# The own tokens' columns in two halves over all partitions, and another order of VectorE's work in the first feed-forward

## What was changed

- The attention's output units are no longer split: `WHOLE` begins with them. Each is used as it landed by `own_out`, two matmuls of 64 tokens, the first 512 output columns on partitions 0 to 63 and the other 512 on partitions 64 to 127, all in one bank. The unit's place is free when it is used.
- The residual of the own tokens is laid out the same way: ScalarE moves its first half of columns to the lower partitions. `own_boundary` works on one array of 128 x 512; the sums of squares of the two halves are added by one matmul with a matrix `both` (`fold_stat`).
- The last feed-forward's down units use `own_out` too; its result isn't folded. The gains of the last boundary are spread before the last down units and not between them. The output leaves in two halves, one from the sync engine's queue and one from ScalarE's.
- In the first feed-forward VectorE makes the second pair's sums of weights two slots later, `hidden(5)` after three of the six leading slots, and the low parts of slots 8 to 12 later (`LATE_SUMS`).

```diff
@@ -78,6 +78,7 @@
 LEAD = 6
+LATE_SUMS = {2: (), 3: (), 4: (8,), 5: (9, 10), 6: (11, 12)}
 HK = KT // 2
@@ -152,7 +153,7 @@
 LO = slice(0, CHUNK)
-WHOLE = range(B_F[OWN_FFN], B_END)
+WHOLE = range(B_W + W_OUT, B_END)
@@ -313,8 +319,8 @@
                 mix.enter_context(nc.sbuf_tensor("use_room", [P, 3, D], F32))
-                at_hi = sb("at_hi", [P, KT, TQ], F32R, mix)
-                at_lo = sb("at_lo", [P, KT, TQ], F32R, mix)
+                at_own = sb("at_own", [P, KT, CHUNK], F32, mix)
+                mix.enter_context(nc.sbuf_tensor("at_room", [P, 3, KT * CHUNK], F32))
                 tail_hi = sb("tail_hi", [P, TAIL - RING, UNIT], F32R, mix)
@@ -680,11 +683,8 @@
                 load_unit(u, stream[u - B_M])
-            for h in range(2):
-
-                sp.wait_ge(x_ready, QUARTERS * (len(POST) - 1) + QUARTERS // 2 * (h + 1))
-                cols = slice(h * WIDE, (h + 1) * WIDE)
-                sp.dma_start(out_d[:, cols], xt[OWN, cols]).then_inc(out_sent, 16)
+            sp.wait_ge(x_ready, QUARTERS * OWN_P + 2)
+            sp.dma_start(out_d[:, 0:WIDE], xt[LO, OWN_COLS]).then_inc(out_sent, 16)
             sp.wait_ge(out_sent, 16 * 2)
@@ -713,14 +714,13 @@
             for g in range(KV):
-                pool.memset(b_k[g][0][HD:P, :], 0.0).then_inc(b_zero, 1)
-                pool.wait_ge(b_zero, 2 * g + 1)
-                pool.memset(b_k[g][1][0:HD, :], 0.0).then_inc(b_zero, 1)
-                pool.wait_ge(b_zero, 2 * g + 2)
-
-            pool.memset(at_hi[:, :, 0:CHUNK].bitcast(F32), 0.0).then_inc(halo_zero, 1)
-            pool.wait_ge(halo_zero, 1)
-            pool.memset(at_lo[:, :, 0:CHUNK].bitcast(F32), 0.0).then_inc(halo_zero, 1)
+                pool.memset(b_k[g][0][HD:P, :], 0.0).then_inc(region_zero, 1)
+                pool.wait_ge(region_zero, 2 * g + 3)
+                pool.memset(b_k[g][1][0:HD, :], 0.0).then_inc(region_zero, 1)
+                pool.wait_ge(region_zero, 2 * g + 4)
+
+            for half in WHERE:
+                pool.tensor_tensor(both[:, half], ident[:, LO], ident[:, OWN], ALU.add).then_inc(region_zero, 1)
@@ -1096,46 +1096,29 @@
-                for h in range(2):
-                    act.wait_ge(gain_spread, 2 * p + h + 1)
+                for h in range(2 if p < OWN_P else 1):
+                    act.wait_ge(gain_spread, p + OWN_P + 1 if p >= OWN_P else 2 * p + h + 1)
                     act.activation((tb, tc)[h][:, :], ps[:, GAIN_BANK[h], :], ACT.Copy)
-
-            def y_square(p, h, src, own):
-                act.activation(sq[own, h, :], src, ACT.Square, accum_out=y_ss[own, p, h:h + 1]).then_inc(y_sq, 1)
...
                 factor = 4.0 if HALVES[p] else 1.0
-                last = p == len(POST) - 1
-                own = OWN if last else slice(0, P)
                 for h in range(2):
...
                         act.wait_ge(unit_used, NEXT[p])
-                    if last:
-                        keep_lo(h, h, WIDE)
-                    else:
-                        y_square(p, h, ps[:, h, :], own)
-                if last:
-                    for h in range(2):
-                        act.wait_ge(y_folded, h + 1)
-                        y_square(p, h, fold[h][own, :], own)
+                    act.activation(sq[:, h, :], ps[:, h, :], ACT.Square, accum_out=y_ss[:, p, h:h + 1]).then_inc(y_sq, 1)
                 act.wait_ge(y_sq, 2 * p + 2)
                 act.wait_ge(y_part_ready, p + 1)
-                act.activation(t_root[own, 2 * p:2 * p + 1], y_ss[own, p, 1:2], ACT.Sqrt, bias=y_part[own, p:p + 1],
+                act.activation(t_root[:, 2 * p:2 * p + 1], y_ss[:, p, 1:2], ACT.Sqrt, bias=y_part[:, p:p + 1],
                                scale=factor / D).then_inc(t_root_ready, 1)
-                if p == len(POST) - 1:
-                    return
                 held = NEXT[p] - HELD_ACT[p]
...
                     g = gain_col(*PRE[p], k)
-                    to, toks = xs_hi[:, k, :], slice(0, TQ)
-                    if p == BEFORE[OWN_FFN]:
-                        to, toks = x_own[:, k, :], OWN
-                    act.activation(to, xs_turned(k)[:, toks], ACT.Copy,
+                    act.activation(xs_hi[:, k, :], xs_turned(k), ACT.Copy,
                                    scale=consts[:, g:g + 1]).then_inc(xs_hi_ready, 1)
@@ -1147,6 +1130,29 @@
                 act.activation(t_root[:, 2 * p + 1:2 * p + 2], t_ss[:, p:p + 1], ACT.Sqrt, bias=eps[:, 0:1],
+                               scale=1.0 / D).then_inc(t_root_ready, 1)
+
+            def own_boundary(p):
+
+                n, factor = p - OWN_P, 4.0 if HALVES[p] else 1.0
+                act.wait_ge(unit_used, NEXT[p])
+                act.activation(sq[:, n, :], ps[:, 0, :], ACT.Square, accum_out=y_ss[:, p, 0:1]).then_inc(y_sq, 1)
+                act.wait_ge(stat_folded, 2 * n + 1)
+                act.activation(t_root[:, 2 * p:2 * p + 1], ps[:, STAT_OWN, 2 * n:2 * n + 1], ACT.Sqrt,
+                               bias=eps[:, HALVES[p]:HALVES[p] + 1], scale=factor / D).then_inc(t_root_ready, 1)
+                if n:
+                    act.wait_ge(x_ready, QUARTERS * OWN_P + 2)
+                    act.dma_start(out_d[:, OWN_COLS], xt[OWN, OWN_COLS]).then_inc(out_sent, 16)
+                    return
+                act.wait_ge(x_turned, QUARTERS * p + 1)
+                for k in range(KT):
+                    g = gain_col(*PRE[p], k)
+                    act.activation(x_own[:, k, :], ps[:, XT_BANK[k % 4], WHERE[k // 4]], ACT.Copy,
+                                   scale=consts[:, g:g + 1]).then_inc(xs_hi_ready, 1)
+                act.wait_ge(x_ready, QUARTERS * p + 1)
+                act.activation(sq[:, 1, :], xt[:, OWN_COLS], ACT.Square, accum_out=t_ss[:, p:p + 1]).then_inc(t_sq, 1)
+                act.wait_ge(stat_folded, 2)
+                act.activation(t_root[:, 2 * p + 1:2 * p + 2], ps[:, STAT_OWN, 1:2], ACT.Sqrt, bias=eps[:, 0:1],
                                scale=1.0 / D).then_inc(t_root_ready, 1)
@@ -1195,8 +1201,8 @@
                         act.activation(gate_b15[:, 1:2], ones[:, 0:1], ACT.Sqrt)
-                        if f == OWN_FFN:
-                            keep_gain(BEFORE[f] + 1)
+                    if f == OWN_FFN and u == round_at(f, NC - 1) - 1:
+                        keep_gain(BEFORE[f] + 1)
                     if f != OWN_FFN and u == round_at(f, NC - 2) + 2:
@@ -1234,9 +1240,9 @@
                 act.wait_ge(po_ready, g + 1)
-                act.activation(at_hi[:, 4 * g:4 * g + 4, OWN],
+                act.activation(at_own[:, 4 * g:4 * g + 4, :],
                                ps[:, PO_BANK[g], 0:4 * CHUNK].rearrange("p (a b) -> p a b", a=4),
-                               ACT.Copy).then_inc(att_hi, 1)
+                               ACT.Copy).then_inc(att_kept, 1)
@@ -1246,9 +1252,12 @@
                     split_after(ub + u)
+                    if u == W_Q + 2:
+
+                        act.activation(xt[LO, OWN_COLS], xt[OWN, 0:WIDE], ACT.Copy).then_inc(x_moved, 1)
                     if u == W_Q:
-                        act.wait_ge(window_landed, 16)
+                        act.wait_ge(small_landed, 3 * 16)
                         act.activation(mask_hi[:, :], window_mask[:, :], ACT.Copy).then_inc(mask_ready, 1)
@@ -1474,7 +1483,9 @@
             def slot_split_lo(s):
-                if (s + 1) % PRODUCTS == 0 and s + 1 < SLOTS:
+                if s == PRODUCTS + 1:
+                    add_weights(1)
+                if (s + 1) % PRODUCTS == 0 and PRODUCTS < s + 1 < SLOTS:
                     add_weights((s + 1) // PRODUCTS)
@@ -1580,11 +1591,13 @@
                     slot_split_lo(s)
-                hidden(5)
+                    if s == 2:
+                        hidden(5)
                 for s in range(SLOTS):
...
                         after_product(*divmod(s - 1, PRODUCTS))
-                    slot_split_lo(s + LEAD)
+                    for v in LATE_SUMS.get(s, (s + LEAD,)):
+                        slot_split_lo(v)
                     for n in range(*HIDDEN_IN.get(s - SLOTS, (0, 0))):
@@ -1808,62 +1821,53 @@
-            def inverse(n, own=slice(0, P)):
+            def inverse(n):
                 dve.wait_ge(t_root_ready, n + 1)
-                dve.reciprocal(t_rs[own, n:n + 1], t_root[own, n:n + 1]).then_inc(t_rs_ready, 1)
+                dve.reciprocal(t_rs[:, n:n + 1], t_root[:, n:n + 1]).then_inc(t_rs_ready, 1)
...
-                if p == len(POST) - 1:
-                    dve.wait_ge(y_folded, h + 1)
-                    own, src = OWN, fold[h][OWN, :]
-                else:
-                    dve.wait_ge(y_sq, 2 * p + h + 1)
-                    own, src = slice(0, P), ps[:, h, :]
-                gained_y = (tb, tc)[h][own, :]
-                dve.tensor_tensor(gained_y, src, gained_y, ALU.mult).then_inc(y_gained, 1)
-
-            def add_quarter(p, q, own=slice(0, P)):
+                dve.wait_ge(y_sq, 2 * p + h + 1)
+                gained_y = (tb, tc)[h]
```

(181 more changed lines are left out.)

## The computation

```python
def reference(x, ...):                      # x: 1 x 512 x 1024 float32
    for i in range(2):
        g = norm_g[i]
        f1 = swiglu(rmsnorm(x, g[0]), ffn_w_gate[i, 0], ffn_w_up[i, 0], ffn_w_down[i, 0])
        x = x + 0.5 * rmsnorm(f1, g[1])
        hm = rmsnorm(x, g[2])
        y = mlstm_mixer(hm, ...) if i == 0 else swa_mixer(hm, ...)
        x = x + rmsnorm(y, g[3])
        f2 = swiglu(rmsnorm(x, g[4]), ffn_w_gate[i, 1], ffn_w_up[i, 1], ffn_w_down[i, 1])
        x = x + 0.5 * rmsnorm(f2, g[5])
    return x

def swiglu(h, w_gate, w_up, w_down):
    return (jax.nn.silu(h @ w_gate) * (h @ w_up)) @ w_down
```

## Where the time went without the edit

| | |
|---|---|
| median of 3 executions | 824.11 us (823.1 to 868.93) |
| the profiled execution | 821.44 us |
| its span, slowest core | 819.7 us (cores 815.0 to 819.7) |
| TensorE busy (PE) | 784.5 us, 96% |
| VectorE busy (DVE) | 600.8 us, 73% |
| ScalarE busy (ACT) | 467.9 us, 57% |
| DMA, whole span | 168.47 MB, 206 GB/s |
| chain that ended last, by engine | PE 83%, DVE 7%, DMA 4%, ACT 3% |

### Profiler output for the unedited kernel

One profiled execution on the slowest core, in us unless ns is written; L12 is line 12 of the kernel. 1 busy time (PEld: TensorE's weight loads), 2 busy tenths in 40 slices (PEclk: granted clock), 3 DMA queues, 4 the chain that ended last, 5 costly groups with the idle time before them and its releaser, 6 DMA issues.

```text
span 819.7 us, 11652 instructions; the slowest of 8 cores (815.0 to 819.7 us)
## 1 busy us (share of the span) xinstructions
PE 784.5 (96%) x4369; PEld 645.0 (79%) x4369; DVE 600.8 (73%) x908; ACT 467.9 (57%) x708; POOL 4.0 (0%) x20
## 2 busy tenths in 40 slices
PE   6999899999999999999999989999999999899984
PEld 5878899999998888898788867888888888773321
DVE  4699999999998223249688778999789997763112
ACT  5554555555575232245653758888788888854213
POOL 0000000000000000000000000000000000000000
PEclk9999999999999999999999999999999999999998
DMA  7612332333333433323754989999999999998994
GB/s 212 181 52 77 101 106 104 105 103 103 105 125 105 125 96 97 97 78 107 218 194 154 290 267 308 315 343 307 345 315 340 329 333 341 324 341 275 326 339 140
DMA packets 50138, 168.47 MB, mean 206 GB/s; under 512 B 5362, under 2 KB 8730, under 8 KB 50082
## 3 DMA queue, kind: packets, MB, share of 16 engines
q1 hardware_dynamic: 50082, 167.73, 63.2%
HBM read 167.44 MB, written 0.26 MB: 205 GB/s over the span
## 4 chain that ended last, share of the span: by engine, by line
PE 83%; DVE 7%; DMA 4%; ACT 3%; issue 2%; SPq 0%; DVEq 0%; ACTq 0%
PE ps L2018 71%; PE ps L2024 6%; DMA spare<-stream 2%; DMA raw<-stream 2%; PE ps L2247 1%; ACT w_hi L759 1%; PE ps L2447 1%; DVE w_lo L1311 1%; DVE xn L1428 1%; DVE xt L1830 1%; DVE oc_lo L1457 1%; PE ps L2403 1%; DMA consts<-consts_in 1%; ACT m_v L957 0%; DVE ta L1415 0%
## 5 line engine op out<-in xcount | busy, mean ns | idle before, releaser
L1311 DVE TENSOR_TENSOR w_lo<-raw,w_hi 128x1024 fp32r<-128x1024 f32 (+1 forms) x77 | 91.2, 1195 | 64.5 <-ACT w_hi L759 64.3
L2018 PE MATMUL ps<-oc_hi,w_hi 128*128 128x256 f32 x448 | 127.8, 285 | 3.3 <-DVE sums L1500 1.9
L2018 PE MATMUL ps<-oc_lo,w_hi 128*128 128x256 f32 x448 | 127.5, 285 | 0.0
L2018 PE MATMUL ps<-oc_hi,w_lo 128*128 128x256 f32 x448 | 127.4, 284 | 0.0
L759 ACT ACTIVATE w_hi<-raw 128x1024 fp32r<-128x1024 f32 (+1 forms) x77 | 78.6, 1032 | 66.0 <-PE ps L2018 55.3
L2018 PEld LDWEIGHTS ps<-oc_hi,w_hi 128*128 128x128 f32 x448 | 86.7, 194 | 4.1 <-DVE w_lo L1487 2.8
L2018 PEld LDWEIGHTS ps<-oc_hi,w_lo 128*128 128x128 f32 x448 | 86.8, 194 | 0.0
L2018 PEld LDWEIGHTS ps<-oc_lo,w_hi 128*128 128x128 f32 x448 | 86.7, 193 | 0.0
L2018 PE MATMUL ps<-w_hi,xs_hi 128*128 128x512 f32 (+1 forms) x180 | 72.3, 402 | 3.9 <-DVE xs_lo L1870 2.1
L2018 PE MATMUL ps<-h_hi,w_hi 128*128 128x512 f32 (+1 forms) x198 | 72.6, 366 | 0.0
L2018 PE MATMUL ps<-h_hi,w_lo 128*128 128x512 f32 (+1 forms) x198 | 72.4, 366 | 0.0
(11 more groups left out here) (347 smaller groups left out, 1736.5 us busy)
## 6 DMA issues: line engine op xcount, KB each, us to landing
raw<-stream SPq DMA_DIRECT2D x61, 512.0 KB, 9.1
deep_mix<-stream SPq DMA_DIRECT2D x50, 512.0 KB, 13.8
raw<-gate_up SPq DMA_DIRECT2D x41, 512.0 KB, 4.7
deep_x<-stream SPq DMA_DIRECT2D x36, 512.0 KB, 14.1
deep_x_hi<-stream SPq DMA_DIRECT2D x33, 512.0 KB, 16.2
deep_x_lo<-stream SPq DMA_DIRECT2D x33, 512.0 KB, 16.3
deep_gain<-stream SPq DMA_DIRECT2D x18, 512.0 KB, 14.2
spare<-stream SPq DMA_DIRECT2D x18, 512.0 KB, 14.9
```

The lines of the kernel that those rows point to most:

```text
L1311: dve.tensor_tensor(lo[:, at, cols], src[:, cols], hi[:, at, cols].bitcast(F32), ALU.subtract).then_inc(lo_split, 1)
L2018: ins = pe.matmul(dst, lhs, rhs, start=start and n == 0, stop=stop and n == 2)
```

## Forecast, written ahead of the run

The prediction took the kernel's end to be bound by its weight transfers. Its terms, 3.0 + 2.2 + 5.8 = 11.0 us less, gave 813.0 us, 8 times in 10 between 808.5 and 818.0 us.

## Timing with the edit

Faster: a run takes 1.1% less time than it did.

| | before | after |
|---|---|---|
| median | 823.15 us | 814.09 us |
| the profiled execution | 821.44 us | 812.83 us |
| its span, slowest core | 819.7 us | 811.1 us |
| span, median of the 8 cores | 817.3 us | 808.8 us |
| TensorE busy | 784.5 us | 780.1 us |

The ratio is 0.9891 (95% interval 0.9876 to 0.9905), that is 9.0 us less (7.8 to 10.2).

The account below looks back on a forecast made before the run.

Parts of the forecast that it names:

- The first feed-forward, 3.0 us: From 80 to 90 us, two thirds of 3.1 us idle and 1.7 us of lowered clock should go: 3.0 us less.
- The attention's output, 3.5 us of TensorE counted as 2.2 us of transfers: Eight unsplit output units save TensorE about 3.5 us, freeing places earlier; the transfers' gap at 740 to 745 us gives 2.2.
- The work behind the last landing, 5.8 us: Tail after 806.35 us: gains spread ahead, units used singly, one fold by matmul; last addition at 811.3 us, not 817.1.
- The way to the slower side: VectorE falls behind after 100 us and held output units starve transfers, 4 us each: about 826 us; over 2% slower 0.02.

Follow-up runs that it names:

- the first timing: The changed kernel first timed beside the kernel before, chip not recorded: 814.09 us against 823.15 us, ratio 0.9891.
- the repetitions on two chips: Later runs of the changed kernel and its variants, each beside the kernel before on the same chip; the changed kernel unaltered took 819.52 us, ratio 0.9935.

## Afterwards

### Why the prediction's time was met, and which of its steps were not

**The time and its cause.** 813.0 us were forecast and 814.09 us measured, with 11.0 us as the gain and 9.0 us (7.8 to 10.2) found; the kernel before took 824.11 us when the forecast was made and 823.15 us beside the changed one, which hides half of the 2.0 us. The main cause is that the second half of the kernel is bound by its weight transfers, 87 MB a core from 540 us on at a DMA share of 1.00. What gained is the work behind the last landing of weights, 11.2 us before and 6.7 us after, and that this landing came 3.8 us earlier in the two traces (805.9 and 802.1 us; all are medians of the cores). That transfers and not TensorE set the end was shown by two runs: 8.2 us of empty matmuls put into the last feed-forward cost nothing (818.27 us against 819.52 us), and 1.05 MB less to load took 3.6 us off.

**Where luck had a part.** Two of the three terms were too high, the first by about 2 us and the last by 1.3 us, and the last landing came earlier by something that no term held. And the time was met in the first timing only: the same kernel took 819.52 us on another chip, outside the forecast's 808.5 to 818.0 us, with a gain of 5.4 us. The forecast had no term for how fast the transfers run.

**The first feed-forward, 3.0 us: the step that failed.** The prediction took an idle time of 3.1 us and 1.7 us of lowered clock from one core, and held that two thirds of both would go as 2.6 us of weight sums leave VectorE's full stretch. The idle time was on all eight cores (TensorE busy 6.8 to 7.0 of 10 us from 80 to 90 us), but the granted clock fell on the profiled core alone, 0.93 and 0.90 against 1.00 on the seven others. And the sums did not leave a full stretch, they moved within one: VectorE stayed busy 9.7 and 9.9 of 10 us, and TensorE idled 2.3 us, 1.6 of them ten microseconds later. Shortly behind that stage, at the first of the mLSTM's key units, the cores were ahead by 0.3 us in the median and 0.8 us in the mean. Even the profiled core, ahead by 2.0 us, gave it back in the mLSTM stage: it came to that unit at 404.35 us against 406.34, and to the spread of the gains behind the stage at 491.53 us against 491.62. In between TensorE waited 1.28 us for VectorE (`m_sc`, which stood behind the low part of a unit for whose landing ScalarE had waited 1.64 us), and the clock fell:

```profile
470.00:475.00 5.00, 3.14 (x17) 2.42 (x17) 3.99 (x10) 3.87 (x11) 0.00 (x0) 0.94 0.96 263
...
475.00:480.00 5.00, 4.61 (x34) 4.05 (x34) 1.62 (x4) 2.05 (x10) 0.00 (x0) 0.71 1.02 363
```

(busy 3.14 of 5 us, then a granted clock of 0.71, as part of the window was at the lower level, 1.2 GHz; before, it was busy 4.49 and at 1.00). With the new order alone the kernel gained 1.1 us, from 2.6 less to 0.3 more. The term was about 2 us too high. By its own figures two thirds of 3.1 and 1.7 us are 3.2 us and not 3.0.

The Trainium skill, TensorE: Matmul & The Clock Gate, Part 1: The HAM clock gate, describes a clock that is lowered after the array has idled and raised once it has been busy again. The trace agrees here in that 0.71 follows idle time, but an idle time alone didn't decide it in the first feed-forward: eight cores idled 3 us and one lost its clock.

**The attention's output, 3.5 us of TensorE counted as 2.2 us of transfers: right in kind.** The prediction held that unsplit output units save TensorE 3.5 us, that this only frees places earlier, and that what it buys is the gap in the transfers near 740 us. Four units went from 5.71 to 3.61 us, and the profiled core used its first unit of the last feed-forward at 736.42 us and not at 739.61 us. The hole (the time that the transfers lack of a full share from 730 to 750 us) went from 1.5 to 3.7 us on the eight cores (median 2.7) to at most 0.6 us (median 0.3). That TensorE's time was not the gain fits the run with the last stage changed alone: with the old attention and the old order in the first feed-forward the kernel was only 0.5 us slower than with the whole change on the same chip. But the hole was taken as a fixed property of the kernel. In the repetitions on two chips, where 327 GB/s were moved and not 331, kernels with the old attention had no hole to close, so this term was about zero, and the whole change gave 5.4 us (3.5 to 7.2) and 819.5 us. The 8.2 us of empty matmuls ahead of the last feed-forward reopened the hole (share 0.12 at 740 to 745 us) and cost 4.5 us against the same matmuls inside the last feed-forward, on the same chip.

The saved time of TensorE did not all arrive: within the attention it now waits longer for VectorE (on the profiled core 3.4 us for `b_p` where it was 1.9 us), and on five of the eight cores the clock fell to the lower level for a part of the window from 720 to 725 us; in the kernel before it stayed at 1.00 there on all eight. Core 1 of the changed kernel, and the waits of the profiled core:

```profile
720.00:725.00 5.00, 3.84 (x14) 1.66 (x16) 1.03 (x3) 0.98 (x2) 0.00 (x0) 0.67 1.02 356
...
PE ps L2556 <- DVE b_p L1963: 3.4, 2, 2.3
```

The share of the transfers stays at 1.02 in that window, so the lowered clock cost nothing at the end.

**Why the last landing came earlier by more than the hole.** Of the 3.8 us, 2.4 are the hole. At 700 us 33.2 MB were left to load after and 33.6 MB before (core medians; 33.4 and 33.5 MB in the mean), worth 0.6 to 1.3 us, of which the small lead out of the first feed-forward can be a part; and from 750 to 800 us the transfers ran at 332 GB/s after and 329 before, worth 0.4 us, for which no cause was found. These links were read from the traces; no run isolates them where the transfers are as fast.

**The work behind the last landing, 5.8 us: right in kind, and mis-sized.** The prediction let the last weights land near 806.7 us and counted 4.6 us from there to the last addition, which made 811.3 us in place of 817.1 us. On that core the last pair of units but one had landed by 806.2 us, and the last unit of the last pair landed at 808.7 us, so the old tail to the addition was 8.4 us and not 10.4. The new one is 3.6 us (804.4 to 808.0 us), shorter than forecast, and the output behind it took 3.1 us where it took 2.6. From the last landing to the end of the span the core went from 11.0 to 6.7 us; over the cores the median is 4.5 us less. With the last stage changed alone the gain was 5.2 us (2.9 to 7.4) and 4.9 us (3.1 to 6.8).

**The way to the slower side.** VectorE didn't fall behind further, and output units held until use didn't starve the transfers: their share from 720 to 735 us is 0.98 to 1.02 on the eight cores.

The Trainium skill, HBM Reference, Specifications (TRN2), gives about 358 GB/s as a core's share of the memory's bandwidth where the two cores of a domain both stream. Here all eight stream, and the traces show 325 to 332 GB/s from 580 to 700 us at a DMA share of 1.00, below the page's share. By the page's figure the 87 MB would take an estimated 243 us; at the 327 GB/s of the repetitions it is an estimated 266 us.

### What to carry to other kernels

Look first for the stretch in which the DMA share is 1.00 up to the last landing: in this kernel only fewer bytes, a hole closed, or less work behind the last landing counted there, and 8 us more of TensorE were no loss where no hole opened. Read the last landing from the last transfer and not from the last one that an engine waits for: the two were 2.5 us apart here. Read a stall and above all a lowered clock on every core before it goes into a sum; deferring work of an engine that is full moves the wait and doesn't remove it. A gain that comes from a hole in the transfers was there at 331 GB/s and not at 327, so take the control on the same chip as the experiment.

### What was not expected of the hardware

- A core's transfer rate between 580 and 700 us differed at the same share of 1.00: about 331 GB/s in the first timing, about 327 on two chips later; whether the chip or the occasion makes the difference is open. By an estimate, 1.3% over 266 us is 3.5 us, over a third of the change's first gain.
- An idle time of 3.1 us in the same place was followed by a lowered granted clock on one core of eight (0.93, 0.90); later 1.9 us of idle time in 5 us were followed by 0.71 on one core, while another core idled 1.7 us there and stayed at 1.00.
- An empty float32 matmul of 128 columns takes 0.23 us, as two instructions of 0.11 us (72 of them in 8.23 us).
